# Expert weights loaded as two 4 KB runs per partition, and table addresses made later on VectorE

## The chip, the cores and the metric

The kernel runs on one core of a Trainium2 chip. The metric is the device time of one execution in microseconds, as the median of several executions. All inputs and weights are float32 in HBM.

## What is computed

One inference step of a one-layer hybrid decoder for 1056 tokens (1024 of a prompt, 32 of samples). A dense part (modulated norm, one wide input projection, three token mixers, gates, output projection, residual) comes first. Behind it stands a mixture of 32 experts, of which each token takes two:

```python
def expert_block(args):
    xb, e = args
    return (jax.nn.silu(xb @ w1[e]) * (xb @ w3[e])) @ w2[e]
...
contrib = y_rows[dest] * w_sorted[:, None].astype(y_rows.dtype)
return jnp.zeros((t, d), y_rows.dtype).at[tok_sorted].add(contrib)
```

w1 and w3 are (32, 1024, 512), w2 is (32, 512, 1024): 2 MB per matrix and expert, 6 MB per expert. A final norm ends the step.

## The kernel before

The program is written by hand, one instruction stream per engine, with semaphores between them. After the dense part (until about 950 us) the router's choice is turned into tables on VectorE, and then the expert stage runs over NB = 33 blocks: 32 experts with up to 128 tokens each, and one further block for an expert with more than 128.

**Weights.** A block needs six chunks of 1 MB: four of w1 and w3 ("up", two chunks per matrix) and two of w2 ("down"). The list CHUNKS holds all NCH = 198 in the order of use. Chunk n is loaded by SyncE (moe_sync, load, chunk_dma L645) into slot n % 13 of the ring wr; from the fourteenth on, the load waits until TensorE has used up chunk n - 13 (semaphore m_c). Chunks 0 to 6 and 12 are loaded ahead, during the dense part's end and the router; chunks 7 to 11 wait for the first gather of tokens (m_xg[0]), and the rest follows in order. A matrix's rows are dealt to the partitions in groups: partition p holds rows 8p to 8p+7 of w1 or w3 (2 KB each) and rows 4p to 4p+3 of w2 (4 KB each), 16 KB in one piece in both cases. An up chunk takes four neighbouring rows of each partition, a down chunk two: 8 KB in one piece.

**Precision by splitting.** ScalarE rounds a chunk into whr (high, L1064), VectorE subtracts that from the raw chunk into wl (low, the function low(n), L1227 as the helper's line). Each product is then three matmuls: high x high, low part of the tokens x high, high x low (step_up L894 to L896, step_down L911 to L913). The index k in these two functions says which 128-row slice of the transposed tokens xTh/xTl (or of the hidden values gTh/gTl) goes with which part of a chunk.

**Order on TensorE** per block b: up(b, 0), transposes of the hidden values of b - 1 (G), up(b, 1), transposes of the next tokens (T, L885), down products of b - 1 (Y), up(b, 2), up(b, 3).

**VectorE ahead of the stage** (moe_vector): token addresses tok0 (L1275), then the addresses dsti of the overflow table (far, dsti, L1276 to L1282, semaphore dst_ok), then the list of overflowing experts, and among these the low parts 0 to 3. With low(3) the preparation ends and the loop over the blocks begins with low(4).

**GpSimd** gathers the tokens of a block (xg), scatters and adds its results (ysb into x1_dram), and writes the overflow table (fill_table) with dsti. Before its loop over the blocks it waits for dst_ok; in the loop the fourth gather comes first, then the table's scatters, then the scatter of results. All DMAs, SyncE's and GpSimd's, share the core's 16 DMA engines.

Of the kernel before, what the change touches and what calls it, by code (L numbers as in the profile page):

```python
# [20 lines left out]
ALU = mybir.AluOpType  # L21
# [3 lines left out]
P = 128  # L25
D = 1024
KD = D // P
# [11 lines left out]
NE, NG, EG, FF = 32, 4, 8, 512  # L39
NR = NG + NE  # L40
KF = FF // P
# [7 lines left out]
NBLK = 9  # L49
# [31 lines left out]
def build(nc, x_prompt, x_sample, c_prompt, c_sample, state_conv_a, state_conv_c, norm1_g, norm2_g,  # L81
# [5 lines left out]
    with ctx:  # L87
        def sem(name):
            return ctx.enter_context(nc.semaphore(name))
# [16 lines left out]
        def at(name, shape, dt, offset):  # L106
            n = int(np.prod(shape[1:])) * size_of[dt]
            return nc.alloc_sbuf_tensor_at(name, shape, dt, offset=offset), offset + (n + 31) // 32 * 32

        def sb(name, shape, dt=F32):  # L110
            t, top[0] = at(name, shape, dt, top[0])
            return t
# [223 lines left out]
        ef = sb("ef", [P, NT, 2])  # L336
# [3 lines left out]
        rk = sb("rk", [P, 2, NT])  # L340
        dsti = sb("dsti", [P, 2, NT], I32)
# [13 lines left out]
        far, o = at("far", [P, 2, NT], F32, o)  # L355
# [226 lines left out]
        dst_ok, tab_sc = sem("dst_ok"), sem("tab_sc")  # L582
# [50 lines left out]
        def expert_rows(w, e, n):  # L633
            rows = w[0, bass.ds(e, 1)] if not isinstance(e, int) else w[0, e:e + 1]
            return rows.rearrange("o (p k) f -> p (o k) f", p=P)

        def up_no(b, c):

            return c if b == 0 else 6 * b - 2 + (c if c < 2 else c + 2)
# [5 lines left out]
        def chunk_dma(eng, dst, e, kind, c, done):  # L645

            if kind == "up":
                src = expert_rows((w1, w3)[c // 2], e, KD)[:, KF * (c % 2):KF * (c % 2) + KF, :]
            else:
                src = expert_rows(w2, e, KF)[:, 2 * c:2 * c + 2, :]  # L650
            eng.dma_start(dst[:].rearrange("p (k f) -> p k f", k=src.shape[1]), src).then_inc(done, 16)

        def moe_sync(sp):
            def load(n, e):
                b, kind, c = CHUNKS[n]
                if n >= RN:
                    sp.wait_ge(m_c, n - RN + 1)
                chunk_dma(sp, wr[n % RN], e, kind, c, m_ld[n % RN])
# [230 lines left out]
        def step_up(pe, s, c, hi, lo):  # L889

            out = z[0][:, c // 2, :]
            for i in range(KF):
                k = KF * (c % 2) + i
                pe.matmul(out, xTh[s][:, k, :], hi[:, i * FF:(i + 1) * FF], start=(k == 0), stop=False)  # L894
                pe.matmul(out, xTl[s][:, k, :], hi[:, i * FF:(i + 1) * FF], start=False, stop=False)  # L895
                last = pe.matmul(out, xTh[s][:, k, :], lo[:, i * FF:(i + 1) * FF], start=False, stop=(k == KD - 1))  # L896
            last.then_inc(m_c, 1)
# [7 lines left out]
        def step_down(pe, c, hi, lo):  # L905

            for i in range(2):
                k = 2 * c + i
                for j in range(2):
                    out, w0 = z[1][:, j, :], i * D + j * 512  # L910
                    pe.matmul(out, gTh[:, k, :], hi[:, w0:w0 + 512], start=(k == 0), stop=False)  # L911
                    pe.matmul(out, gTl[:, k, :], hi[:, w0:w0 + 512], start=False, stop=False)  # L912
                    last = pe.matmul(out, gTh[:, k, :], lo[:, w0:w0 + 512], start=False, stop=(k == KF - 1))  # L913
            last.then_inc(m_c, 1)
# [6 lines left out]
        def moe_tensor(pe):  # L921
# [44 lines left out]
            def up(b, c):  # L966
                n = up_no(b, c)
                if c == 0:
                    pe.wait_ge(m_xl, b + 1)
                    pe.wait_ge(m_sg, b)  # L970
                elif c == 2:
                    pe.wait_ge(m_g2, b)
                pe.wait_ge(m_lo, n + 1)
                step_up(pe, b % 2, c, whr[n % HN], wl[n % RN])
# [8 lines left out]
            def Y(b):  # L983
                pe.wait_ge(m_gl, b + 1)
                if b:
                    pe.wait_ge(m_y, b)
                else:
                    pe.wait_ge(wk_ok, 2)
                for c in range(2):
                    n = down_no(b, c)  # L990
                    pe.wait_ge(m_lo, n + 1)
                    step_down(pe, c, whr[n % HN], wl[n % RN])
# [232 lines left out]
        def moe_vector(dve):  # L1225
            def tt(out, a, b, op):
                return dve.tensor_tensor(out, a, b, op)  # L1227
# [22 lines left out]
            for p0 in range(SMP, P, 32):  # L1250
                last = dve.memset(ohs[p0:p0 + 32, NT - 1, :], 0.0)
# [21 lines left out]
            dve.tensor_scalar(tb0[:], tbn[:], -1.0, float(OOB), ALU.mult, ALU.add)  # L1273
            dve.drain()
            dve.tensor_scalar(tok0[:], tb0[:], TPAD - 1, None, ALU.bitwise_and).then_inc(tok_ok, 1)  # L1275
            dve.tensor_scalar(far[:], rk[:], float(P), float(NBLK * P * NE), ALU.is_lt, ALU.mult)  # L1276
            dve.drain()
            dve.scalar_tensor_tensor(far[:], rk[:], float(NE), far[:], ALU.mult, ALU.add)
            dve.drain()
            for k in range(2):  # L1280
                last = tt(dsti[:, k, :], far[:, k, :], ef[:, :, k], ALU.add)
            last.then_inc(dst_ok, 1)  # L1282

            def low(n):
                if n >= NCH:
                    return
                dve.wait_ge(m_hi, n + 1)
                tt(wl[n % RN][:], wr[n % RN][:], whr[n % HN][:].bitcast(F32), ALU.subtract).then_inc(m_lo, 1)

            def rows_low(s):  # L1290
                tt(xTl[s][:], q[0][:, :, :].rearrange("p b (k t) -> p (b k) t", t=P), xTh[s][:].bitcast(F32),
                   ALU.subtract).then_inc(m_xl, 1)

            def weight_rows(out, tmp, code):

                dve.tensor_scalar(tmp, code, P - 1, None, ALU.bitwise_and)
                dve.tensor_scalar(out, code, 7, None, ALU.logical_shift_right)
                dve.drain()
                return dve.scalar_tensor_tensor(out, tmp, float(2 * TPAD // P), out, ALU.mult, ALU.add)

            def result(s):
                tt(ysb[s][:], z[1][:, :, :].rearrange("p b c -> p (b c)"), gfac[:], ALU.mult).then_inc(m_y, 1)

            def gate():
                tt(gs[:], hsg[:], z[0][:, 1, :], ALU.mult).then_inc(m_g2, 1)

            def hidden_low():
                tt(gTl[:], q[1][:, 0, :].rearrange("p (k t) -> p k t", t=P), gTh[:].bitcast(F32),
                   ALU.subtract).then_inc(m_gl, 1)
# [30 lines left out]
            for c in range(3):  # L1340
                last = tt(ohw[:, c], oh[:].rearrange("p k t e -> p (k t) e"),
                          wpart[:, c].rearrange("p k t -> p (k t)").unsqueeze(2).to_broadcast([P, 2 * NT, NE]), ALU.mult)
# [14 lines left out]
            dve.tensor_scalar(xrow[:, 1, MAXX:MAXX + 1], xrow[:, 0, MAXX:MAXX + 1], 1.0, 0.0, ALU.subtract, ALU.max)  # L1357
            dve.tensor_scalar(xrow[:, 2, :], xrow[:, 2, :], 1.0, None, ALU.max).then_inc(xrow_ok, 1)
            low(3)
            for b in range(NB):  # L1360
                n0 = up_no(b, 0)
                if b:
                    dve.wait_ge(m_c, n0)
                    dve.wait_ge(m_sg, b)
                    if b > 1:
                        dve.wait_ge(m_G, b - 1)
                    gate()
                    low(n0 + 3)
                    low(n0 + 4)
                    dve.wait_ge(m_gT, b)  # L1370
                    hidden_low()
                    low(n0 + 5)
                else:
                    low(4)
                if b + 1 < NB:
                    dve.wait_ge(m_xT, b + 2)
                    rows_low((b + 1) % 2)
                if b:
                    low(n0 + 6)
                    low(n0 + 7)  # L1380
                    dve.wait_ge(m_c, n0 + 4)
                    dve.wait_ge(m_w, b)
                    if b >= 3:
                        dve.wait_ge(m_sc[(b - 1) % 2], 16 * ((b - 1) // 2))
                    result((b - 1) % 2)
                    low(n0 + 8)
                else:
                    low(5)
                    low(6)
                if b == 2:  # L1390
                    dve.memset(wps[:], 0.0)
                    dve.drain()
                    dve.tensor_copy(wps[:, :, 0:NT - 1, 0], wk[:, :, 0:NT - 1])
                    dve.tensor_copy(wps[:, :, NT - 1, 1:2], wk[:, :, NT - 1:NT]).then_inc(wk_ok, 1)
                if b == NE - 4:
                    dve.wait_ge(o_i, 16)
                    dve.tensor_scalar(xtok[:], xcol[:], TPAD - 1, None, ALU.bitwise_and)
                    weight_rows(xw[:, 0:1], xw[:, 1:2], xcol[:]).then_inc(o_c, 1)
# [1763 lines left out]
```

## Time and profile before

| | us |
|---|---|
| median of 3 runs | 1626.35 (1626.03 to 1627.31) |
| the profiled execution | 1624.84 |
| its span in the profile | 1622.9 |
| TensorE busy | 1556.6 (96%) |
| VectorE busy | 1263.9 (78%) |
| ScalarE busy | 808.0 (50%) |

The profile is of one execution. Its span is divided into 40 slices of 40.6 us for the strips; the expert stage lies in slices 24 to 38. TensorE's matmuls overlap each other in the profile, so that a busy TensorE need not be at its peak. The share of a DMA queue is the time that its packets took, against 16 engines over the stretch. The packets of 4 bytes among them belong to the loads' semaphores and to tables.

### The profile page before, as it was taken

The page shows a single profiled execution, that of the slowest core. Times are in us where ns is not written, and L with a number is a line of the kernel's source. Part 1 is how long each engine was busy: PE and PEld are TensorE (multiplying, and loading weights), DVE is VectorE, ACT ScalarE, POOL GpSimd, SP SyncE. Part 2 cuts the span into 40 slices and gives each one's busy share as a digit, 9 for nine tenths or more (in the row PEclk, how much of TensorE's full clock was granted, in tenths as well). Part 3 has the DMA queues.
Part 4 walks back from the last instruction along what each step waited for, and adds up shares of the span by engine and source line. Part 5 has one row for each costly group of instructions (what it writes and reads, how often), then busy time and mean ns, then how long its engine had stood idle before and what let it go on. Part 6 is the DMA issues. An engine that isn't in the chain of part 4 may idle for free.

```text
span 1622.9 us, 23255 instructions
## 1 busy us (share of the span) xinstructions
PE 1556.6 (96%) x9121; PEld 1338.8 (82%) x9121; DVE 1263.9 (78%) x1695; ACT 808.0 (50%) x871; POOL 296.8 (18%) x240
## 2 busy tenths in 40 slices
PE   6999999999999999999999998999999999999990
PEld 3777788788889999999999977888888888888870
DVE  4668877755838898877455469999999999999975
ACT  4222232335333223323242356878887888777771
POOL 2310000000000000002000202566333233222311
PEclk9999999999999999999999999999999999999995
DMA  9965233424424332225223647999999999999964
GB/s 337 321 199 177 83 85 91 140 80 147 131 85 156 105 91 76 80 88 151 59 85 98 227 183 316 393 379 386 379 378 378 382 376 385 378 376 376 373 231 144
DMA packets 214431, 361.45 MB, mean 223 GB/s; under 512 B 15461, under 2 KB 164021, under 8 KB 188970
## 3 DMA queue, kind: packets, MB, share of 16 engines
q1 hardware_dynamic: 196732, 323.89, 55.6%
q0 software_dynamic: 16944, 33.92, 7.2%
q10 hardware_dynamic: 646, 2.15, 0.3%
q8 instruction: 73, 1.20, 0.3%
q14 instruction: 36, 0.29, 0.1%
HBM read 346.12 MB, written 32.49 MB: 233 GB/s over the span
## 4 chain that ended last, share of the span: by engine, by line
PE 82%; DMA 7%; DVE 7%; issue 1%; ACT 1%; DVEq 1%; SPq 0%; ACTq 0%; POOLq 0%
PE z L2814 16%; PE z L2816 16%; PE z L2815 16%; PE z L896 6%; PE z L894 6%; PE z L895 6%; DMA wr<-in_w_dram 5%; PE z L911 3%; PE z L913 3%; PE z L912 3%; PE q L2705 2%; PE q L2724 1%; PE q L885 1%; DVE wl L1227 1%; DVE conv L2235 1%
## 5 line engine op out<-in xcount | busy, mean ns | idle before, releaser
L1227 DVE TENSOR_TENSOR wl<-wr,whr 128x2048 fp32r<-128x2048 f32 x198 | 446.8, 2284 | 1.3 <-ACT whr L1064 1.3
L1064 ACT ACTIVATE whr<-wr 128x2048 fp32r<-128x2048 f32 x198 | 376.9, 1914 | 81.9 <-DMA wr<-in_w_dram 47.5
L2814 PE MATMUL z<-h_hi,w_hi 128*128 128x272 f32 (+1 forms) x1248 | 406.7, 326 | 2.3 <-DVE h_lo L2054 1.8
L2816 PE MATMUL z<-h_hi,w_lo 128*128 128x272 f32 (+1 forms) x1248 | 402.5, 322 | 0.0
L2815 PE MATMUL z<-h_lo,w_hi 128*128 128x272 f32 (+1 forms) x1248 | 401.3, 322 | 0.0
L2054 DVE TENSOR_TENSOR w_lo<-w_raw,w_hi 128x1024 fp32r<-128x1024 f32 (+1 forms) x168 | 179.4, 1068 | 127.9 <-ACT w_hi L1753 127.9
L2814 PEld LDWEIGHTS z<-h_hi,w_hi 128*128 128x128 f32 x1248 | 234.7, 188 | 28.3 <-issue 7.3
L2816 PEld LDWEIGHTS z<-h_hi,w_lo 128*128 128x128 f32 x1248 | 234.4, 188 | 16.6
L2815 PEld LDWEIGHTS z<-h_lo,w_hi 128*128 128x128 f32 x1248 | 234.8, 188 | 15.7 <-issue 0.2
L894 PE MATMUL z<-whr,xTh 128*128 128x512 f32 x528 | 209.3, 396 | 0.0
L896 PE MATMUL z<-wl,xTh 128*128 128x512 f32 x528 | 206.4, 391 | 0.0
L895 PE MATMUL z<-whr,xTl 128*128 128x512 f32 x528 | 205.8, 390 | 0.0
L2235 DVE SCALAR_TENSOR_TENSOR conv<-a_in,parT,conv 128x512 f32<-128x512 f32 x360 | 193.8, 582 | 14.5 <-issue 1.3
L1753 ACT ACTIVATE w_hi<-w_raw 128x1024 fp32r<-128x1024 f32 (+1 forms) x168 | 150.3, 929 | 44.8 <-DMA w_raw<-in_w_in_dram 44.6
L1931 ACT ACTIVATE sig<-z 128x512 f32<-128x512 f32 (+1 forms) x48 | 29.3, 611 | 266.3 <-PE z L2816 266.3
L796 POOL DMA_INDIRECT x_rows<-ysb,tok x32 | 91.6, 2862 | 354.1 <-DVE ysb L1227 340.5
L896 PEld LDWEIGHTS z<-wl,xTh 128*128 128x128 f32 x528 | 99.3, 188 | 21.2
L894 PEld LDWEIGHTS z<-whr,xTh 128*128 128x128 f32 x528 | 99.8, 189 | 19.5
L895 PEld LDWEIGHTS z<-whr,xTl 128*128 128x128 f32 x528 | 99.5, 189 | 19.6
L911 PE MATMUL z<-whr,gTh 128*128 128x512 f32 x264 | 106.0, 402 | 4.9 <-DVE gTl L1227 4.9
L912 PE MATMUL z<-whr,gTl 128*128 128x512 f32 x264 | 103.1, 390 | 0.0
L913 PE MATMUL z<-wl,gTh 128*128 128x512 f32 x264 | 103.1, 390 | 0.0
(457 smaller groups left out, 2222.7 us busy)
## 6 DMA issues: line engine op xcount, KB each, us to landing
wr<-in_w_dram SPq DMA_DIRECT2D x198, 1024.0 KB, 19.1
w_raw<-in_w_in_dram SPq DMA_DIRECT2D x104, 512.0 KB, 3.7
ada<-in_w_ada_dram SPq DMA_DIRECT2D x6, 2048.0 KB, 14.3
w_raw<-in_w_branch_dram SPq DMA_DIRECT2D x48, 256.0 KB, 2.6
w_raw<-in_w_out_dram SPq DMA_DIRECT2D x16, 512.0 KB, 4.0
ada_h<-in_w_ada_dram SPq DMA_DIRECT2D x2, 2048.0 KB, 15.0
ada_u<-in_w_ada_dram SPq DMA_DIRECT2D x2, 2048.0 KB, 9.8
ada_m<-in_w_ada_dram SPq DMA_DIRECT2D x2, 2048.0 KB, 10.6
```

The source lines that it names most:

```text
L894: pe.matmul(out, xTh[s][:, k, :], hi[:, i * FF:(i + 1) * FF], start=(k == 0), stop=False)
L895: pe.matmul(out, xTl[s][:, k, :], hi[:, i * FF:(i + 1) * FF], start=False, stop=False)
L896: last = pe.matmul(out, xTh[s][:, k, :], lo[:, i * FF:(i + 1) * FF], start=False, stop=(k == KD - 1))
L911: pe.matmul(out, gTh[:, k, :], hi[:, w0:w0 + 512], start=(k == 0), stop=False)
L912: pe.matmul(out, gTl[:, k, :], hi[:, w0:w0 + 512], start=False, stop=False)
L1064: act.activation(whr[n % HN][:], wr[n % RN][:], ACT.Copy).then_inc(m_hi, 1)
L1227: return dve.tensor_tensor(out, a, b, op)
L2054: return dve.tensor_tensor(out, a, b, op)
L2235: last = dve.scalar_tensor_tensor(out, x, wt, out, ALU.mult, ALU.add)
L2814: pe.matmul(out, w_hi[w][:, k, :], hi[:, k, t0:t1], start=(k == 0), stop=False)
L2815: pe.matmul(out, w_hi[w][:, k, :], lo[:, k, t0:t1], start=False, stop=False)
L2816: last = pe.matmul(out, w_lo[w][:, k, :], hi[:, k, t0:t1], start=False, stop=(k == kn - 1))
```

## The change

Every weight chunk is made of two runs of 4 KB per partition in place of one of 8 KB. The partition's 16 KB are cut into four quarters; chunk 0 of a matrix takes the first and the third, chunk 1 the second and the fourth. The index k of the products follows: for up chunk c % 2 = 0 it runs 0, 1, 4, 5 and for 1 it runs 2, 3, 6, 7; for down chunk c it is c and c + 2. On VectorE the four instructions (and two drains) that make dsti stand behind low(3) in place of behind tok0.

```diff
@@ -645,10 +645,11 @@
             if kind == "up":
-                src = expert_rows((w1, w3)[c // 2], e, KD)[:, KF * (c % 2):KF * (c % 2) + KF, :]
+                h = c % 2
+                src = expert_rows((w1, w3)[c // 2], e, KD).rearrange("p (a b) f -> p a (b f)", a=2)[:, :, 2 * h * FF:(2 * h + 2) * FF]
             else:
-                src = expert_rows(w2, e, KF)[:, 2 * c:2 * c + 2, :]
-            eng.dma_start(dst[:].rearrange("p (k f) -> p k f", k=src.shape[1]), src).then_inc(done, 16)
+                src = expert_rows(w2, e, KF).rearrange("p (a b) f -> p a (b f)", a=2)[:, :, c * D:(c + 1) * D]
+            eng.dma_start(dst[:].rearrange("p (a f) -> p a f", a=2), src).then_inc(done, 16)
@@ -890,7 +891,7 @@
             for i in range(KF):
-                k = KF * (c % 2) + i
+                k = 4 * (i // 2) + 2 * (c % 2) + i % 2
@@ -905,7 +906,7 @@
             for i in range(2):
-                k = 2 * c + i
+                k = c + 2 * i
@@ -1273,13 +1274,6 @@
             dve.tensor_scalar(tok0[:], tb0[:], TPAD - 1, None, ALU.bitwise_and).then_inc(tok_ok, 1)
-            dve.tensor_scalar(far[:], rk[:], float(P), float(NBLK * P * NE), ALU.is_lt, ALU.mult)
-            dve.drain()
-            dve.scalar_tensor_tensor(far[:], rk[:], float(NE), far[:], ALU.mult, ALU.add)
-            dve.drain()
-            for k in range(2):
-                last = tt(dsti[:, k, :], far[:, k, :], ef[:, :, k], ALU.add)
-            last.then_inc(dst_ok, 1)
@@ -1357,6 +1351,13 @@
             low(3)
+            dve.tensor_scalar(far[:], rk[:], float(P), float(NBLK * P * NE), ALU.is_lt, ALU.mult)
+            dve.drain()
+            dve.scalar_tensor_tensor(far[:], rk[:], float(NE), far[:], ALU.mult, ALU.add)
+            dve.drain()
+            for k in range(2):
+                last = tt(dsti[:, k, :], far[:, k, :], ef[:, :, k], ALU.add)
+            last.then_inc(dst_ok, 1)
             for b in range(NB):
```

## Rows read from the trace of the kernel before

**Rows 1.** The page: busy times by engine, and the DMA strip of 40 slices.

```profile
PE 1556.6 (96%) x9121; PEld 1338.8 (82%) x9121; DVE 1263.9 (78%) x1695; ACT 808.0 (50%) x871; POOL 296.8 (18%) x240
...
DMA  9965233424424332225223647999999999999964
```

**Rows 2.** Stretches: length, busy by engine, clock, DMA share, GB/s.

```profile
980.00:1020.00 40.00, 37.34 (x197) 31.58 (x198) 38.66 (x37) 25.70 (x19) 9.53 (x7) 0.95 0.93 370
1020.00:1060.00 40.00, 40.00 (x191) 33.55 (x190) 38.40 (x26) 31.93 (x23) 24.23 (x11) 1.00 1.01 392
...
1500.00:1540.00 40.00, 38.85 (x182) 32.27 (x181) 37.14 (x27) 31.00 (x22) 12.43 (x5) 1.00 0.99 374
```

**Rows 3.** Chain that ended last (start, us), and TensorE's timeline at its last T.

```profile
1026.04 0.88 PE q L885 x8
...
1434.37 0.88 PE q L885 x8
...
1479.99 25.51 DMA wr<-in_w_dram
...
1544.19 1.04 PE L885 MATMUL q<-ident,xg 128*128 128x128 f32 x8
```

**Rows 4.** Weight tile wr: issues in four stretches, the times to landing.

```profile
DMA to landing us min/median/max: 8.2/10.4/12.3
...
L651 SPq DMA_DIRECT2D wr<-in_w_dram x34: 327/328/328, 1020.1 to 1118.5; - x34
...
DMA to landing us min/median/max: 9.4/12.7/14.9
...
DMA to landing us min/median/max: 20.5/22.8/25.7
...
DMA to landing us min/median/max: 25.3/25.8/27.9
```

The four times to landing are of the loads issued from 984.3 to 1017.4 (11 loads), from 1020.1 to 1118.5 (34, whose issue row stands ahead of it), from 1321.9 to 1416.6 (33) and from 1461.5 to 1498.5 (13).

**Rows 5.** SyncE's timeline: start, us, line, what.

```profile
983.00 2.61 SPq L651 DMA_DIRECT2D wr<-in_w_dram  x5
```

**Rows 6.** Timeline of ScalarE at the end of the weights.

```profile
1567.56 1.92 ACT L1064 ACTIVATE whr<-wr 128x2048 fp32r<-128x2048 f32 x1 [2.20 <-DMA wr<-in_w_dram]
```

**Rows 7.** The page: all DMA packets by size, and the weight loads.

```profile
DMA packets 214431, 361.45 MB, mean 223 GB/s; under 512 B 15461, under 2 KB 164021, under 8 KB 188970
...
wr<-in_w_dram SPq DMA_DIRECT2D x198, 1024.0 KB, 19.1
```

**Rows 8.** DMA, 920 to 930 us (weights alone): packets; queue's packets, MB, share.

```profile
DMA packets 587, 4.19 MB, mean 419 GB/s; under 512 B 62, under 2 KB 77, under 8 KB 77
...
q1 hardware_dynamic: 586, 4.18, 100.5%
```

**Rows 9.** DMA, 1577 to 1579 us, then 1573 to 1580 us (4 KB rows).

```profile
DMA packets 231, 0.84 MB, mean 420 GB/s; under 512 B 26, under 2 KB 26, under 8 KB 231
...
q1 hardware_dynamic: 231, 0.84, 103.1%
...
DMA packets 829, 2.93 MB, mean 418 GB/s; under 512 B 118, under 2 KB 118, under 8 KB 828
```

**Rows 10.** DMA, 18 to 28 us (adaLN weights, 2 KB runs alone).

```profile
DMA packets 1920, 3.87 MB, mean 387 GB/s; under 512 B 32, under 2 KB 32, under 8 KB 1920
```

**Rows 11.** DMA queues, 1020 to 1120 us: SyncE's (q1) and GpSimd's (q0).

```profile
q1 hardware_dynamic: 4688, 34.14, 85.2%
q0 software_dynamic: 2020, 4.16, 15.8%
```

**Rows 12.** Timelines of VectorE and GpSimd around the moved instructions.

```profile
977.38 0.17 DVE L1276 TENSOR_SCALAR far<-rk 128x18 f32<-128x18 f32 x1
...
978.04 0.15 DVE L1227 TENSOR_TENSOR bval<-bval,need 32x8 f32<-32x8 f32 x1
...
992.58 4.47 DVE L1227 TENSOR_TENSOR wl<-wr,whr 128x2048 fp32r<-128x2048 f32 x2
...
997.16 0.99 POOL L792 DMA_INDIRECT xg<-h_rows,tok  x1 [10.81 <-PE q L885]
```

## The prediction

> **What bounds the kernel now.** I read the page's two strips first. TensorE is busy in 96% of the span, and in the last two fifths of it, the expert stage, the DMA strip stands at 9 as well [rows 1]. Two resources at once can't both be the bound, so the question is which of them the other waits for. The table by stretches shows the DMA engines at 0.93 to 1.01 of their time from 980 us on, and TensorE without a gap until about 1460, with gaps afterwards [rows 2]. The chain of waits puts TensorE's transposes L885, one set per expert block, 17.75 us apart from 1026.04 to 1434.37 (23 blocks), and then names 25 us long waits for a weight load [rows 3]. A reader who stops there says "TensorE for 23 blocks, DMA for the last six". The third view corrects this: the time from the issue of a weight chunk to its landing has a median of 10.4 us in the first stretch, 12.7 around 1070, 22.8 around 1370 and 25.8 at the end [rows 4]. Chunks are issued as ring slots come free, so a growing time to landing means that the queue in front of the DMA engines grows: they deliver less than TensorE consumes from the start, and the 13 slots of the ring pay the difference until it is used up, near 1443. The engines never run dry in between. So the weight stream is one uninterrupted job from its first issue behind the gather at 983.00 [rows 5] to the last landing, which ScalarE takes at 1567.56 [rows 6]: 584.5 us, and any change of the time per chunk lengthens or shortens it directly. Behind it the finish (loads of the output rows, their normalisation and the stores) hangs on its end.
>
> The number of chunks in it: 198 in all [rows 7], 8 of which are loaded ahead of the stage, so 190; 190 x 128 partitions / 16 engines = 1520 runs of 8 KB per engine. The 8 KB is in the trace: of 214431 packets 25461 are 8 KB or more, and 198 x 128 = 25344 [rows 7]. 584.5 / 190 x 6 = 18.46 us per block, against TensorE's 17.75: that is the 4% by which the queue grew.
>
> **Part 1, two runs of 4 KB.** Bytes, number of loads, slots, waits and matmuls stay. Each of the 1520 runs becomes two, and the whole price is what a second packet costs an engine. No row shows weights in 4 KB packets, so I bound it by four readings.
> (a) Quiet 8 KB stream: 509 weight packets in 10 us, 16 engines x 10 us / 509 = 314.3 ns each; by their own busy time, 100.5%, 315.9 ns [rows 8].
> (b) Quiet 4 KB stream (output rows being loaded, 1577 to 1579): 231 - 26 = 205 packets in 2 us. By their busy time, 103.1%, 160.9 ns, twice that 321.9: 6.0 ns more than (a). But the shares add up to more than the 100% there, so packets overlap; by the rate it is 32 / 205 = 156.1 ns, twice that 312.2: 2.1 ns less than (a) [rows 9].
> (c) A longer 4 KB stretch with GpSimd's queue beside it, as in the expert stage: 829 - 118 = 711 packets in 7 us, 112 / 711 = 157.5 ns, twice that 315.1: 0.8 ns more [rows 9].
> (d) The 2 KB stream of the adaLN weights: 1920 - 32 = 1888 packets in 10 us, 84.7 ns each [rows 10]. A line through 2 KB and 8 KB has (314.3 - 84.7) / 6 = 38.3 ns per KB and 8.2 ns per packet.
> So a second packet costs between -2.1 and +8.2 ns. (c) is nearest in kind, but seven microseconds count to about half a per cent, 1.5 ns; (d) is a long stream and says that packets do cost. I take the mean of the four, 3.2 ns: 1520 x 3.2 = 4.9 us, all of it on the path, with ends of -3 and +12.5 us.
>
> The Trainium skill, "DMA: Bandwidth & Descriptors", section "Why small descriptors are slow (HBM only)", gives every packet a fixed overhead of about three cycles inside the engine; at the 850 MHz that the same page uses for the fabric this is an estimate of 3.5 ns, or 5.4 us over the stream. It speaks against the change and its size lies between readings (c) and (d).
>
> SyncE's issue of a weight load takes 0.33 us now [rows 4]; even twice that, once per 3.1 us, is covered by its waits for slots. TensorE's order of k changes which slice of the activations goes with which chunk; the instructions, their number and the first and last k of an accumulation are as before: nothing. The eight early chunks land in the router's time: nothing. GpSimd's gathers and scatters keep their 4 KB packets; they share the engines with the weights either way, 15.8% and 85.2% around 1070 [rows 11].
>
> **Part 2, the overflow table's addresses.** Removed between the tokens' addresses and the list's first step at 978.04: VectorE's instructions from 977.38 on, 0.66 us [rows 12]. They lie ahead of everything VectorE does for the first block, so TensorE's first product comes up to 0.66 us sooner. They are put behind the fourth low part: that starts 0.66 sooner than 992.58, ends at 994.1, and the addresses are done at 994.8, so the fifth low part, next in VectorE's queue, is exactly where it was, and TensorE, which waits for it, too. Who waits for the addresses: GpSimd, with its fourth gather queued behind the wait; it starts at 997.16, held by TensorE [rows 12], 2.4 us after the addresses are ready. If that cover were gone, the slot_table scatters would start later, in a stage with none waiting for them. Nothing in this part comes ahead of the start of the weight stream, since the gather that releases it follows the tokens' addresses, which are not moved. Its gain is therefore off the bound: 0, between -0.7 and 0 us.
>
> **Sum.** The profiled execution took 1624.84 us (span 1622.9 and 1.9 around it), 1.5 below the median of the three shown, 1626.35. 1624.84 + 4.9 + 0 = 1629.7 in its terms, 1631.2 on the median.
>
> **Rivals.**
> *No price per packet.* The overlap seen in (b) hides it: 0 us, with the -2.1 and +0.8 ns readings -3 to +1 us. Speaks for it: the only 4 KB rows there are. Against: they are short, and (d).
> *Faster: shorter turns between the queues.* Around 1070 the weight queue's 34.14 MB, 4167 packets of 8 KB, took 85.2% of 1600 us, 327 ns each, 11 ns more than the 315.9 of the quiet stream [rows 8, 11]: they wait for GpSimd's packets in between. If with 4 KB a turn costs half, 5.5 ns return, 8.4 us. It decides the sign once it beats the price per packet, and it is capped: TensorE at its own pace would have had its last transposes at 1434.37 + 6 x 17.75 = 1540.9 instead of 1544.2 [rows 3], 3.3 us, and ScalarE's last wait for a chunk is 2.2 [rows 6]. So -5.5 us, 1620.8, with TensorE then the bound. Against: the 4 KB stretch beside GpSimd's queue (c) shows no gain over the quiet one.
> *Much slower: half of the memory's channels.* A chunk now touches every second 4 KB of the matrix. If that lay on half the channels, the chunk would run below the engines' rate; at the 387 GB/s of rows 10 instead of 419 it would be +8% of 584, 48 us. [...] Against it stands a row of this kernel: the adaLN load takes 2 KB out of every 24 KB, always the same quarter of an 8 KB stretch, and still keeps 387 GB/s at full shares [rows 10].
> *The change doesn't do what it says.* The two runs could be merged into one packet on the way: 0 us. Source runs 4 KB apart leave little room for it.
>
> **How the numbers follow.** Price per packet, 0.62: from +1.5 to +12.5 us, of which 0.50 is above 3.3 us. No price 0.18. Faster by turns 0.14. Channels 0.03, no change in the packets 0.03. A measurement of this kernel tells about 0.2%, 3.3 us, from no change. Slower: 0.50 + 0.03 = 0.53; same: 0.12 + 0.18 + 0.03 = 0.33; faster: 0.14. The forecast is 1631.2. The range takes in the upper end of the price (1638.9) and the other side's cap (1620.8), rounded out by the 1 us in which runs differ: 1620 to 1640. The likeliest case's own range is 1628 to 1639.
>
> **What would show it.** The page's packets: some 50700 of 4 KB where 25344 of 8 KB were, 25344 more in all. Quiet 4 KB weights between 920 and 930: below 419 GB/s if the price is there. The time to landing should climb faster than before and reach 25 us earlier than 1443, and TensorE's first wait for a chunk should move ahead with it; the last landing should come about 5 us later. If it is the turns, the time to landing climbs more slowly, and 17.75 us per block holds past 1443. The first product should stand 0.6 us earlier, with the first load behind the gather still at 983. It would be wrong if the stream isn't unbroken, that is if the engines idled in a stretch that the 40 us windows average away, or if the finish doesn't follow the last chunk.

## Result and profile after

| | before | after |
|---|---|---|
| median of the runs, us | 1626.83 (1626.03 to 1627.45, 4 runs) | 1641.71 (1640.02 to 1644.34, 4 runs) |
| ratio, 95% interval | | 1.0093 (1.0076 to 1.0111) |
| the profiled execution | 1624.84 | 1644.34 |
| its span | 1622.9 | 1642.4 |

The change costs 14.9 us, three times the 4.9 that were forecast, and the time lies 1.7 us above the range. The page after the change, its DMA strip, its packets by size and its weight loads (answering to [rows 1, 7]):

```profile
DMA  9965332424435232234223559999999999999974
...
DMA packets 239775, 361.45 MB, mean 220 GB/s; under 512 B 15461, under 2 KB 164021, under 8 KB 239658
...
wr<-in_w_dram SPq DMA_DIRECT2D x198, 1024.0 KB, 21.8
```

239775 - 214431 = 25344 packets more, with the same 361.45 MB: each run of 8 KB became two packets of 4 KB, as announced.

Stretches of the changed kernel (length, busy by engine, clock, DMA share, GB/s), to be held against [rows 2]:

```profile
1020.00:1120.00 100.00, 100.00 (x477) 83.93 (x476) 95.81 (x61) 81.42 (x58) 58.40 (x24) 1.00 1.02 378
1120.00:1220.00 100.00, 98.97 (x468) 82.80 (x467) 91.75 (x55) 77.45 (x53) 38.95 (x17) 1.00 1.00 362
1220.00:1320.00 100.00, 96.55 (x453) 79.95 (x452) 91.04 (x55) 77.91 (x55) 26.36 (x11) 1.00 0.99 360
1320.00:1420.00 100.00, 96.12 (x447) 79.42 (x446) 89.14 (x53) 76.04 (x53) 24.09 (x10) 1.00 1.01 363
```

and the same four of the kernel before:

```profile
1020.00:1120.00 100.00, 100.00 (x477) 83.91 (x476) 95.70 (x60) 81.26 (x58) 58.83 (x24) 1.00 1.01 384
1120.00:1220.00 100.00, 100.00 (x473) 83.78 (x472) 94.60 (x57) 80.57 (x56) 43.52 (x17) 1.00 1.01 382
1220.00:1320.00 100.00, 100.00 (x475) 83.85 (x474) 95.50 (x58) 81.61 (x58) 29.45 (x11) 1.00 1.00 380
1320.00:1420.00 100.00, 100.00 (x477) 83.92 (x476) 94.06 (x57) 80.38 (x56) 34.40 (x12) 1.00 1.00 380
```

The DMA share stays near 1.00 in both. What the engines deliver in that time falls only from 384 to 378 GB/s in the first stretch; in the other three, 380 to 382 become 360 to 363, and there TensorE, without a gap before, is now short by 1 to 4 us in each 100. The second place to look is the chain of waits: TensorE's transposes keep their 17.75 us up to 1167.66, and then the first wait for a chunk comes. The chain of the kernel before has it 262 us later (the first line; [rows 3] has its transposes); the other three are of the changed kernel.

```profile
1443.47 24.82 DMA wr<-in_w_dram
...
1149.91 0.88 PE q L886 x8
1167.66 0.88 PE q L886 x8
1181.76 23.76 DMA wr<-in_w_dram
```

Last, the two ends of the stream, in the timelines of SyncE and ScalarE (answering to [rows 5, 6]):

```profile
983.03 4.23 SPq L652 DMA_DIRECT2D wr<-in_w_dram  x5
...
1586.82 1.92 ACT L1065 ACTIVATE whr<-wr 128x2048 fp32r<-128x2048 f32 x1 [2.61 <-DMA wr<-in_w_dram]
```

Same start, and an end 1586.82 - 1567.56 = 19.3 us later; the span grew by 19.5. So the loss arises in the weight stream, and the finish follows its last chunk one to one. (This profiled execution is the longest of its four runs; the medians differ by 14.9.)

### The profile page after: what moved, and what is told of

Same layout as the page of the kernel before. It is cut to its first block, busy times and chain, and to the rows that moved or that the text cites. A ratio compares the mean times of both kernels' runs of the same rounds, so it can differ in the third digit from the quotient of the medians.

```text
span 1642.4 us, 23255 instructions
## 1 busy us (share of the span) xinstructions
PE 1560.4 (95%) x9121; PEld 1337.8 (81%) x9121; DVE 1264.2 (77%) x1695; ACT 806.5 (49%) x871; POOL 283.9 (17%) x240
## 2 busy tenths in 40 slices
DMA packets 239775, 361.45 MB, mean 220 GB/s; under 512 B 15461, under 2 KB 164021, under 8 KB 239658
## 4 chain that ended last, share of the span: by engine, by line
PE 69%; DMA 16%; DVE 9%; issue 2%; ACT 1%; SPq 1%; DVEq 1%; ACTq 0%; POOLq 0%
PE z L2815 16%; PE z L2817 16%; PE z L2816 16%; DMA wr<-in_w_dram 12%; PE z L895 3%; PE z L897 3%; PE z L896 3%; DVE wl L1228 3%; PE z L912 2%; PE z L913 2%; PE z L914 2%; PE q L2706 2%; DVE conv L2236 1%; DMA w_raw<-in_w_in_dram 1%; DMA x_rows<-ysb,tok 1%
```

## Experiments

All times are medians, and differences are against the kernel before measured beside them (1626.3 to 1626.8). Two causes stand beside the packets' price (P in the expectations): the addresses, A (a chunk now touches every second 4 KB), and the number of chunks in flight, Q, because SyncE's issue of a load, 0.33 us before [rows 4], is held up in the changed kernel. Weight tile wr, loads issued from 1020 to 1118 and from 1458 to 1499:

```profile
L652 SPq DMA_DIRECT2D wr<-in_w_dram x34: 539/540/2085, 1019.7 to 1118.1; - x34
...
DMA to landing us min/median/max: 12.3/16.9/22.6
...
L652 SPq DMA_DIRECT2D wr<-in_w_dram x14: 2287/2374/7030, 1457.9 to 1498.6; - x14
...
DMA to landing us min/median/max: 21.8/22.2/22.8
```

An issue takes 0.54 us, and 2.4 at the median once the queue is long. With (1586.82 - 983.03) / 190 = 3.18 us per chunk, about 22 / 3.18 = 7 chunks are in flight where 25.8 / 3.08 = 8.4 were.

### Which part

runs_alone is the kernel before with part 1 of the diff, table_alone with part 2.

> The kernel before with part 1 alone: two 4 KB runs per partition and the products' order; the overflow table's addresses stay where they were. All three theories of the cost of part 1 (P: a price per DMA packet; A: the addresses, every second 4 KB of a matrix in one chunk; Q: fewer chunks in flight, since SyncE's issue is held up) expect the whole loss here: +15 us against the kernel before (1641 to 1642), within 2 us of the changed kernel. If part 2 carries some of the loss, this run is short of +15 by that.

Measured: 1641.9 (1640.8 to 1644.4), +15.2, ratio 1.0091 (1.0075 to 1.0106).

> The kernel before with part 2 alone: the addresses made behind the fourth low part. Expected within 1 us of the kernel before (1626 to 1627): the weight stream starts at 983 as before and its end sets the time; TensorE's first product of the stage comes 0.6 us earlier and that is lost in waits for weights at the end. If the finish hung on TensorE, it would be 0.6 us faster; if GpSimd's scatters or the fifth low part were held up, slower by up to 1 us.

Measured: 1625.78, ratio 0.9996 (0.9987 to 1.0005). The whole loss is part 1, and part 2 is worth nothing that can be measured. Its instructions stand where the prediction put them. VectorE and GpSimd of the changed kernel:

```profile
992.15 2.27 DVE L1228 TENSOR_TENSOR wl<-wr,whr 128x2048 fp32r<-128x2048 f32 x1
994.35 0.16 DVE L1354 TENSOR_SCALAR far<-rk 128x18 f32<-128x18 f32 x1
994.59 0.18 DVE L1356 SCALAR_TENSOR_TENSOR far<-rk,far 128x18 f32<-128x18 f32 x1
994.84 0.25 DVE L1228 TENSOR_TENSOR dsti<-far,ef 128x9 int32<-128x9 f32 x2
995.00 2.29 DVE L1228 TENSOR_TENSOR wl<-wr,whr 128x2048 fp32r<-128x2048 f32 x1
...
996.71 1.44 POOL L793 DMA_INDIRECT xg<-h_rows,tok  x1 [10.80 <-PE q L886]
```

The addresses are done by 995.1, and GpSimd, which has been held by TensorE, goes on at 996.7.

### Packets or addresses

swap4k keeps the old addresses and makes 4 KB packets by writing the halves in swapped order:

```diff
-            eng.dma_start(dst[:].rearrange("p (k f) -> p k f", k=src.shape[1]), src).then_inc(done, 16)
+            src = src.rearrange("p (a b) f -> p a (b f)", a=2)
+            eng.dma_start(dst[:].rearrange("p (a f) -> p a f", a=2)[:, ::-1, :], src).then_inc(done, 16)
...
-            for i in range(KF):
-                k = KF * (c % 2) + i
+            for i in (2, 3, 0, 1):
+                k = KF * (c % 2) + (i + 2) % 4
```

> The kernel before with its addresses (8 KB in one piece per partition and chunk), but the two 4 KB halves of a run are written to the slot in swapped order, so that each needs its own packet; the products take them from there. P (price per packet, 9 to 10 ns): +14 us, as in the changed kernel. A (addresses): 0, as every chunk reads the memory as before. Q (chunks in flight): +15 as well, as the descriptors are as many as in the changed kernel.

Measured: 1638.2 (1637.8 to 1639.4), +11.5, ratio 1.0073 (1.0057 to 1.0088). Its page has the same packets as the changed kernel's:

```profile
span 1636.0 us, 23255 instructions
...
DMA packets 239775, 361.45 MB, mean 221 GB/s; under 512 B 15461, under 2 KB 164021, under 8 KB 239658
```

runs_swapped is runs_alone with the same swap of the two runs in the slot, to see whether the missing 3.7 us belong to the swap:

```diff
-            eng.dma_start(dst[:].rearrange("p (a f) -> p a f", a=2), src).then_inc(done, 16)
+            eng.dma_start(dst[:].rearrange("p (a f) -> p a f", a=2)[:, ::-1, :], src).then_inc(done, 16)
```

> The changed kernel's addresses (two 4 KB runs 8 KB apart, part 1 alone), with the two runs written to the slot in swapped order, as in the run with swapped halves of one piece. If the 3.7 us between that run (+11.5) and the two runs in natural order (+15.2) are the addresses: +15. If the swap itself saves them: +11.5.

Measured: 1642.62 (1639.8 to 1643.9), +16.1, ratio 1.0096 (1.0079 to 1.0113). The swap saves nothing, so the separate addresses cost some 4 us, and twice as many packets cost 11.5: 11.5 / 1520 = 7.6 ns for each further one, averaged over the stream.

That average isn't a constant price. Two stretches of swap4k, to be held against the 384 and 382 GB/s of the kernel before, and the weights' queue from 1120 to 1220 in the kernel before, then in swap4k ([rows 11] has 1020 to 1120 before):

```profile
1020.00:1120.00 100.00, 100.00 (x477) 83.90 (x476) 95.81 (x61) 81.43 (x58) 58.00 (x24) 1.00 1.02 381
1120.00:1220.00 100.00, 100.00 (x473) 83.69 (x472) 92.97 (x56) 78.24 (x54) 40.44 (x17) 1.00 1.00 367
...
q1 hardware_dynamic: 4864, 35.44, 89.6%
...
q1 hardware_dynamic: 8859, 34.16, 89.3%
```

From 1020 to 1120 the queue of swap4k has 33.84 MB in 85.6% of the time. By the queue's busy time, 8 KB took 327.2 ns before and 331.6 in swap4k in the first stretch, 4.4 ns more, and 331.4 and 342.6 in the second, 11.2 ns more. The growth falls together with SyncE's issue of a load, which takes 0.6 us at the median in the first stretch of swap4k and 2.3 in the second. In strided2k (below) both come sooner: 2.6 us per issue and 360 GB/s already from 1020 to 1120. Whether the longer queue, the issue that is held up or something else raises the price isn't shown.

Then three packets more in place of one, once with the addresses spread (strided2k) and once with them kept (swap2k):

```diff
-                src = expert_rows((w1, w3)[c // 2], e, KD)[:, KF * (c % 2):KF * (c % 2) + KF, :]
+                src = expert_rows((w1, w3)[c // 2], e, KD).rearrange("p (a b) f -> p a b f", b=2)[:, :, c % 2, :]
...
-                src = expert_rows(w2, e, KF)[:, 2 * c:2 * c + 2, :]
+                src = expert_rows(w2, e, KF)[:, :, c * FF:(c + 1) * FF]
```

> Four runs of 2 KB per partition and chunk, every second 2 KB of the partition's 16 KB; for w2 a chunk is then one half of the columns for all rows. Three packets more per 8 KB in place of one. P with 9 to 10 ns per packet: 3 x 1520 x 9 to 10 ns = +41 to +45 us, about 1669. A: no reason for three times the loss of the changed kernel; about +15 if the loss comes from touching only half of the memory. Q: more than +15, as still fewer chunks are in flight, without a firm number.

Measured: 1657.82 (1656.7 to 1658.7), +31.1, ratio 1.0193 (1.0177 to 1.0208).

```diff
+            src = src if kind == "up" else src.rearrange("p k (a f) -> p (k a) f", a=2)
+            eng.dma_start(dst[:].rearrange("p (a f) -> p a f", a=4)[:, ::-1, :], src).then_inc(done, 16)
```

> The kernel before with its addresses (8 KB in one piece), the four 2 KB pieces of a run written to the slot in reversed order: 2 KB packets, memory read as before. P: +41 to +45 us, the same as with 2 KB runs spread over the memory. A: 0. The difference to the run with 2 KB runs spread over the memory is what the addresses alone cost at equal packets.

Measured: 1657.68 (1656.9 to 1659.0), +31.2, ratio 1.0195 (1.0179 to 1.021). 31.2 / 4560 = 6.8 ns per packet. It is less than the 9 to 10 that were expected, which had been read off the first result with the 4 us of addresses in it. At 2 KB the addresses cost nothing that can be measured, so "every second piece is touched" isn't what they cost at 4 KB; why two runs of 4 KB spread over 12 KB cost 4 us, and four of 2 KB don't, stays open.

### Does a chunk cost the same wherever it stands

In the kernel before TensorE has no gap over the first 20 blocks or so, and seems to hide what happens there. first_half gives part 1 to the blocks 0 to 16 only, last_half to the rest, by a flag at the load and at the products:

```diff
-                chunk_dma(sp, wr[n % RN], e, kind, c, m_ld[n % RN])
+                chunk_dma(sp, wr[n % RN], e, kind, c, m_ld[n % RN], b < 17)
```

> Two 4 KB runs per partition for the experts 0 to 16 only, 8 KB in one piece for the others; 94 of the 190 chunks of the stream. Unbroken stream, each chunk costs the end the same wherever it stands: 94/190 of 15.2 = +7.5 us. If a chunk costs only where TensorE already waits for weights (as the busy TensorE of the first 20 blocks suggests), the loss of this half is hidden: 0 to +3 us.

Measured: 1635.78, +9.3, ratio 1.0055 (1.0038 to 1.0072).

> The same for the blocks from 17 on, 96 of the 190 chunks. Unbroken stream: +7.7 us, as for the first half. If only chunks near TensorE's waits cost: +12 to +15 us, nearly the whole loss.

Measured: 1633.76, +7.3, ratio 1.0047 (1.003 to 1.0063). Stretches of first_half, then of last_half:

```profile
1020.00:1120.00 100.00, 100.00 (x477) 83.93 (x476) 95.60 (x61) 80.62 (x58) 59.69 (x24) 1.00 1.02 373
1120.00:1220.00 100.00, 99.26 (x465) 82.52 (x464) 91.62 (x56) 77.58 (x54) 37.37 (x16) 1.00 1.00 360
...
1320.00:1420.00 100.00, 98.44 (x460) 81.83 (x459) 92.59 (x55) 79.41 (x54) 25.41 (x11) 1.00 0.98 374
```

```profile
1120.00:1220.00 100.00, 100.00 (x473) 83.79 (x472) 94.60 (x57) 80.55 (x56) 43.50 (x17) 1.00 1.00 381
...
1320.00:1420.00 100.00, 98.55 (x467) 81.94 (x465) 91.38 (x56) 78.16 (x55) 29.93 (x12) 1.00 1.01 363
```

The switch falls between 1220 and 1320, a stretch left out here because it holds both kinds. On either side of it, in one and the same execution, the rate is lower where the chunks are in 4 KB packets: 360 against 374 GB/s in first_half, 363 against 381 in last_half. And the half that lay under a TensorE without gaps costs no less than the other: 9.3 + 7.3 = 16.6, against 15.2 for all. The loss is a sum over the stream's chunks; a busy TensorE hid none of it that can be measured.

### Chunks in flight

ring11 lets each load wait for two chunks more than its slot needs (n - RN + 3 for n - RN + 1 in moe_sync's load).

> The kernel before, but a chunk's load waits for two chunks more than its slot needs, so that about two chunks fewer are in flight, some 6.5 in place of 8.5; in the changed kernel there were about 7. P and the unbroken stream: the DMA engines still always have work, so the end stays, 0 to +1 us, only TensorE's first wait for weights comes earlier (near 1350). Q (the loss comes from fewer chunks in flight): about +15 us.

Measured: 1631.7, +5.3, ratio 1.0033 (1.002 to 1.0047). Neither of the two. The stage's start shows where it comes from. From 985 to 1005 us the DMA engines' strip has a hole, and the stream moves 396 GB/s where the kernel before moves 411; from 1003 to 1020 (the last line) the hole is larger, 347 GB/s against 411, which alone is 1.1 MB or 3 us.

```profile
DMA  8999999999999999999999999986696999999999
...
DMA packets 1529, 7.93 MB, mean 396 GB/s; under 512 B 423, under 2 KB 423, under 8 KB 702
...
1003.00:1020.00 17.00, 16.75 (x81) 13.89 (x80) 16.80 (x11) 13.28 (x11) 1.90 (x1) 1.00 0.93 347
```

So two more, with the longer wait from chunk 40 on only, for two and for three chunks (ring11_late, ring10_late):

```diff
-                    sp.wait_ge(m_c, n - RN + 1)
+                    sp.wait_ge(m_c, n - RN + (1 if n < 40 else 3))
```

> 8 KB runs as before; from chunk 40 on a load waits for two chunks more than its slot needs, so that the stage's start is as before and only the number of chunks in flight later falls to about 6.5 (the changed kernel: 7). If depth costs nothing: 0 to +1 us. If the engines lose some of their rate with fewer chunks in flight, as the rates at the end of the run with the wait from the start suggest (370 against 376 GB/s), 1.6% of the 190 to 250 us in which TensorE then waits for weights: +3 to +4 us, and so much of the changed kernel's loss would be depth and not the packets' own price.

Measured: 1627.69, +1.4, ratio 1.0007 (0.9998 to 1.0017).

> As ring11_late with three chunks more, about 5.5 in flight, TensorE waiting for weights from about 1150 on as in the changed kernel. If depth costs nothing: 0 to +2 us. If it does: more than twice ring11_late's loss, +8 us or more.

Measured: 1631.96, +5.6, ratio 1.0033 (1.0022 to 1.0044). Two of its stretches:

```profile
1020.00:1120.00 100.00, 100.00 (x477) 83.93 (x476) 95.61 (x61) 81.03 (x58) 59.03 (x24) 1.00 0.97 361
1120.00:1220.00 100.00, 100.00 (x473) 83.80 (x472) 94.59 (x57) 80.95 (x56) 43.50 (x17) 1.00 1.00 380
```

The stretch in which the longer wait sets in runs at 361 GB/s with a DMA share of 0.97: (384 - 361) x 100 us = 2.3 MB, at 380 GB/s 6 us of transfer that nothing makes up for later, and as much as the medians differ by. In the next stretch, with 12.5 us to landing, some four chunks in flight, the rate is 380 again. A hole costs; few chunks in flight hardly do. A small share isn't excluded: the span of this profiled execution is 8.9 us longer, so some 3 us lie behind the hole, and from 1420 to 1500, where TensorE waits for chunks, the rate is 365 GB/s, 376 in the kernel before. ring11_late, with 20.5 us to landing late in the stage, has 6.6 chunks in flight there against the changed kernel's 7, and its interval reaches to +2.8 us: by this run that is the most that depth alone can have of the 15. All three runs issue a load in 0.33 us, as the kernel before does; an issue that is held up is not among what they test.

### How much is there to gain

light loads only a quarter of eight of the chunks and lets the products use that quarter four times, so that it leaves out three quarters of those weights:

```diff
+                if n in LIGHT:
+                    sp.dma_start(wr[n % RN][:, 0:FF], expert_rows(w2, e, KF)[:, 2, 0:FF]).then_inc(m_ld[n % RN], 16)
+                    return
```

> The kernel before with eight chunks (the second down chunk of experts 8 to 15) cut to a quarter: 2 KB per partition are loaded and the products use these for all four parts, so these experts' results are not the reference's. 6.3 MB less to move, at 379 GB/s 16.6 us of DMA time, with TensorE's matmuls as before. Unbroken stream: the time falls until TensorE is the bound, by 5 to 8 us. If TensorE's pace already set the time for most of the stage, as the chain of waits has it, the fall is at most what the last blocks waited, about 5 us, which is the same bound: what tells is the size of this cap, -5 to -8, and not -16.

Measured: 1617.68, -8.8, ratio 0.9948 (0.9932 to 0.9963). That is 0.8 beyond the 5 to 8 us that were expected. Of 16.6 us less transfer, 8.8 arrive; its last transposes stand 17.75 us apart up to the end (1504.91, 1522.66 in the chain of waits), and no wait for a chunk is left in the chain. So TensorE is the bound once the stream is some 9 us shorter.

early2 tries to collect part of that: part 2, and chunks 7 and 8 ahead of the wait for the first gather.

```diff
-            sp.wait_ge(m_xg[0], 16)
-            for n in (7, 8, 9, 10, 11):
-                load(n, CHUNKS[n][0])
+            for n in (7, 8):
+                load(n, CHUNKS[n][0])
+            sp.wait_ge(m_xg[0], 16)
+            for n in (9, 10, 11):
+                load(n, CHUNKS[n][0])
```

> The kernel before with part 2, and chunks 7 and 8 issued as soon as the dense part is done, ahead of the wait for the first gather, when the DMA engines idle; chunks 9 to 11 still wait. Unbroken stream: 5.5 us of the stream move into idle time, less about 1 us for the gather that now shares the engines: -3 to -5 us against the kernel before. If the stage's end hung on TensorE's start, it would be slower by the delay of the gather, +1 us.

Measured: 1627.44, ratio 1.0006 (0.9997 to 1.0015). The expected 3 to 5 us didn't come. The stretch from 1003 to 1020 us, of early2 and of the kernel before:

```profile
1003.00:1020.00 17.00, 14.59 (x70) 11.84 (x69) 17.00 (x11) 11.68 (x9) 3.37 (x2) 1.00 0.92 344
```

```profile
1003.00:1020.00 17.00, 16.75 (x80) 13.89 (x79) 16.87 (x11) 13.41 (x10) 1.54 (x1) 1.00 1.01 411
```

All 13 slots were filled sooner, none came free before TensorE had used its first chunks, and the stream ran dry: (411 - 344) x 17 us = 1.1 MB, 3 us. Counted from 950 to 1060 us, SyncE's queue had moved 34.87 MB in early2 and 35.47 MB in the kernel before: the head start was used up by then. The stream's start was not only the issue at 983; TensorE's first products bind it as well.

pairs16k goes the other way with the packets: from chunk 26 on, two chunks in neighbouring slots are one load with 16 KB in one piece. The page counts 64 such loads of 2 MB, not the 66 of the expectation.

```diff
+                if paired[n]:
+                    src = expert_rows(w2 if kind == "down" else (w1, w3)[c // 2], e, KF if kind == "down" else KD)
+                    sp.dma_start(wpair[n % RN][:].rearrange("p (k f) -> p k f", k=src.shape[1]), src).then_inc(m_ld[n % RN], 16)
+                    return
```

> The opposite change: from chunk 26 on, where the slots of an even chunk and the next are neighbours in SBUF (10 of 13 cases), the two are one load of 2 MB with 16 KB in one piece per partition; the rest as in the kernel before. 66 pairs, 66 x 8 = 528 packets fewer per engine. Price per packet 7 to 8 ns from the runs with 4 KB and 2 KB packets: -3.7 to -4.2 us against the kernel before (1622 to 1623); the cap by TensorE is -9. If the price is one of small packets alone and 8 KB is large enough: 0. Against it: a pair is issued one chunk later than its first slot comes free, which costs like half a chunk less in flight, up to +2 us.

Measured: 1634.0, +7.7, ratio 1.0046 (1.0032 to 1.006). Two stretches:

```profile
1120.00:1220.00 100.00, 100.00 (x473) 83.80 (x472) 94.21 (x56) 78.31 (x55) 41.54 (x17) 1.00 1.00 381
1220.00:1320.00 100.00, 97.79 (x462) 81.43 (x461) 91.56 (x56) 76.92 (x56) 22.57 (x10) 1.00 0.97 370
```

With full engines the rate is 381 where 8 KB packets gave 382: no gain from packets above 8 KB shows. And a load that waits for two slots leaves the engines idle for 3% once TensorE waits for weights. No kernel that was tried is measurably faster than the one before with the whole work done.

## Why the prediction was wrong

**The bound: right.** The time follows the weight stream, not TensorE's pace, in which the chain of waits shows most of the stage. The two halves cost about the same, +9.3 and +7.3 us, and start, end and span moved as the stream's sum says. One limit had been missed: "unbroken from 983" held only because the ring was filled just in time; early2 and ring11 made holes at the start, so TensorE's start counts as well.

**The number of extra packets: right.** 25344 in the profile, 1520 per engine and stream.

**The price per packet: the step that failed.** The term was 1520 x 3.2 ns = 4.9 us. The prediction took 3.2 ns as the mean of four values, three of which came from the 4 KB rows of (b) and (c). swap4k shows 7.6 ns on average, 11.5 us, swap2k and strided2k 6.8, and the addresses, put at nothing in the sum, add some 4 us. Reading (d), the line through the two long quiet streams of 2 KB and 8 KB, had said 8.2 ns or 12.5 us. The readings (b) and (c), from 2 and 7 us of output rows, pulled it down. They weren't a miscount: the same loads run as fast in the changed kernel, between 1595 and 1597 us

```profile
DMA packets 224, 0.83 MB, mean 416 GB/s; under 512 B 21, under 2 KB 21, under 8 KB 224
```

while weights in 4 KB packets, quiet and alone from 920 to 930, don't come near it:

```profile
DMA packets 972, 3.75 MB, mean 375 GB/s; under 512 B 49, under 2 KB 60, under 8 KB 971
```

375 against 419 GB/s in [rows 8]. A burst of 4 MB of output rows isn't the stream that was to be priced, and the mean gave it three quarters of the weight. But the quiet weights wouldn't have given the price either: by reading (a)'s working, 16 x 10 us / (971 - 49) = 173.5 ns, twice that 347, they have 33 ns more per 8 KB than before. swap4k, with the old addresses, moves 387 GB/s there and has 26 ns more, against its 4 and 11 in the stage. SyncE had issued the loads of this stretch by 922 us, so an issue that is held up isn't the reason here; which condition sets the price stays open.

The range's upper end stood on (d) by the rate alone, while (b) had been read by the rate and by the busy time. The queue's share in (d) is

```profile
q1 hardware_dynamic: 1920, 3.87, 105.1%
```

By busy time a 2 KB packet takes 89.1 ns there, and the line to the 315.9 ns of (a) has 13.5 ns per packet: 20 us, an end that would have held the 14.9. As it stood, the range left no room for the 4 us of addresses, a cost for which the prediction had only one large rival at 0.03.

**SyncE's issue: put at nothing, and not settled.** The issue takes 0.54 us, within the doubling that was allowed for, but it is held up to 2.3 us later in the stage. The DMA share shows no gap from it; a part in the longer packets isn't excluded.

The Trainium skill, "DMA: Bandwidth & Descriptors", section "Why small descriptors are slow (HBM only)", gives about three cycles per packet, by which the prediction estimated 5.4 us. The runs show twice that per packet here, on average; its direction, against the change, was right.

**Part 2: right.** 0 was predicted, 0.9996 (0.9987 to 1.0005) measured; the first product came at 988.18 in place of 988.91, and that is lost in waits for chunks.

**The rivals.** "No price" and "faster by turns" are refuted by swap4k, and "the change doesn't do what it says" by the 25344 further packets. Half of the memory's channels, at 48 us, didn't happen, and 2 KB runs show no address cost at all. Of what would show the steps, the packets, the slower quiet weights and the earlier first wait came as written; the end came 19.3 us later in the profile, not 5. The time to landing rose faster but stopped at 22 us, where SyncE's issue is held up.

## What to carry to other kernels

When the DMA share is 1.0 and the time to landing grows from the start of a stage, the stage's time is the sum of its transfers, however busy the compute engine looks: price a change of the loads over every load. Don't price packets from a burst of a few microseconds or from a quiet stretch: the one showed next to no price here, the other 26 to 33 ns, and the stage has some 7 on average. Where readings differ by more than their errors, their mean is no estimate; keep the range that they span, and read each of them in the same ways. Keep runs at 8 KB; splitting them costs some 7 ns per packet and engine over the stage here, and joining them to 16 KB gave nothing.

## What was not expected of the hardware

SyncE's issue of a 1 MB load takes 0.33 us with 128 runs and 0.54 with 256, and when the queue is long it is held up: 2.4 us at the median, up to 7.8. The DMA engines still had work, their share at 1.00. But the packets are slower in the same stretches, for a reason that no run separates: a further 4 KB packet cost 4.4 ns from 1020 to 1120 us and 11.2 from 1120 to 1220 in swap4k. Two 4 KB runs of a partition 8 KB apart cost some 4 us more over the stream than one 8 KB piece cut in two (1641.9 and 1642.6 against 1638.2), while four 2 KB runs cost the same either way (1657.8 and 1657.7).
